# Seven block products instead of eight in the down-projection of a gated MLP layer, their weight sums made by GpSimd during the up-projection

## The chip, the cores and the metric

One core of a Trainium2 chip. The metric is the device time of one execution in microseconds (us), as the median of several runs. An execution with the profiler on gives the trace that all rows below come from.

## The reference, cut to what matters

The kernel computes one layer of a hybrid backbone over 1024 latent tokens of width 1024: an input projection, windowed attention beside a convolution module, an output projection, and a gated MLP. The part at issue is the MLP, in float32:

```python
up = depthwise_conv(h2 @ w_up[l], ffn_conv_w[l], ffn_conv_b[l])   # (1024, 1024) @ (1024, 5632)
gate, val = jnp.split(up, 2, axis=-1)
x = x + g2 * ((jax.nn.silu(gate) * val) @ w_down[l])              # (1024, 2816) @ (2816, 1024)
```

## The kernel before

Every float32 product is made of three matmuls on operands split into a high part (`fp32r`) and a low remainder: high by high, high by low, low by high. ScalarE makes most high parts by a copy, VectorE makes the low ones by a subtraction of two SBUF tensors.

**Up-projection** (2816 hidden features in `FT` = 22 tiles of 128). It already uses Strassen's scheme in Winograd's form: per tile `j` seven products (`PRODUCTS`, L1470), each of 4 blocks x 3 matmuls of 128x512, so 84 matmuls a tile. VectorE's queue is the body at L1856, written out in a fixed order: the weight sums (`w_sums`, L1762, two SBUF inputs), the low parts of the next tile's weights (`split_low`, L1744, two SBUF inputs), five adds that combine products (`add`, L1833: one input in PSUM, one in SBUF), the width-3 convolution's side taps (L1840, L1844, two SBUF tensors) and the product `hid` (L1900, two SBUF tensors). TensorE runs tile `j`'s products 1, 6, 5, 7, 2, 3, 4; product 3 waits for VectorE's add `u4` of the same tile and product 4 for its add `c22`. Weights for later tiles are loaded by SyncE two tiles ahead. Hidden tiles 0 to 19 are stored to HBM (`hid_scratch`), the last two stay in SBUF. GpSimd has nothing to do in this stage.

**Down-projection**. Two halves of 512 output columns; each half sums 22 steps of 128 hidden features over 8 row tiles of 128 tokens, 3 matmuls each (L1517 to L1519). So 2 x 22 x 8 x 3 = 1056 matmuls of 128x512. All eight PSUM banks hold one half. Per step SyncE loads a 256 KB piece of `w_down` into one of two buffers `dn_raw`, ScalarE makes `dnh`, VectorE `ah`, `dnl` (L1852) and `al` (L1854). The hidden tiles come back from HBM as six large copies (L1392), issued from the last tile of the up-projection on as its operands' memory comes free. After each half VectorE multiplies each bank by the gate `g2b` (L1915), GpSimd or VectorE adds the residual `x1` (L1944, L1951, L1919) and the result goes out. The last two steps of a half are merged, so that the banks end one after another, 6 matmuls apart.

```python
def down_product(half, s, kind, t):
    b, c_ = place(half, s, kind), slice(t * P, (t + 1) * P)
    pe.matmul(ps[:, t, :], ah[b][:, 0, c_], dnh[b][:], start=(kind == "first"), stop=False)
    pe.matmul(ps[:, t, :], ah[b][:, 0, c_], dnl[b][:], start=False, stop=False)
    return pe.matmul(ps[:, t, :], al[b][:, 0, c_], dnh[b][:], start=False, stop=(kind == "last"))
```

## Time and profile before

| | |
|---|---|
| median of 3 runs | 1262.68 us (1261.58 to 1265.69) |
| the profiled execution | 1265.57 us, of which 1263.8 us are the span from its first to its last instruction |
| mean granted TensorE clock | 0.968 of full speed |
| TensorE, VectorE, ScalarE, GpSimd busy | 94%, 70%, 41%, 10% of the span |

In the span, attention and the rest before the MLP end near 590 us, the up-projection runs to about 1018 us and the down-projection to the end. Times in the rows are from the span's start. PE is TensorE's matmul, DVE is VectorE, ACT ScalarE, POOL GpSimd, SP SyncE. L1470 is line 1470 of the kernel before. A matmul's shown duration includes its pipeline, so the pace is read from start to start.

### The profile page before, as it was taken

Reading aid. Unit: us, or ns where it says so; the run is one execution under the profiler, and the core shown is the slowest. Engines: PE = TensorE matmul, PEld = TensorE weight load, DVE = VectorE, ACT = ScalarE, POOL = GpSimd, SP = SyncE. Lnnn points to the kernel's source line nnn. Section 1 sums busy time; section 2 is a strip of 40 time slices with the busy share of each in tenths; the row PEclk is TensorE's granted clock in tenths of the full one; section 3 lists DMA queues with packets and bytes.
Section 4 is the critical chain, followed back from the end, with each engine's and each line's share of the span. In section 5 each row is a group of like instructions: output and inputs, shape, how many; then the busy total and the mean of one; then the engine's idle time right before and its main releaser. Section 6 shows DMA issues by size and latency. Waiting matters only on the chain.

```text
span 1263.8 us, 16827 instructions
## 1 busy us (share of the span) xinstructions
PE 1185.3 (94%) x5917; PEld 979.6 (78%) x5917; DVE 882.7 (70%) x1325; ACT 523.3 (41%) x876; POOL 131.2 (10%) x140
## 2 busy tenths in 40 slices
PE   5799999898999879997899999999999999999998
PEld 1378888798978867775688888888888878887887
DVE  0479988689864634356899988888888864456445
ACT  4452356855555653544454444454454321111110
POOL 2100111044552020000000000000000000013001
PEclk9899999989999959998899999999999999999999
DMA  9222555439998005212213322322323273222112
GB/s 380 94 71 88 115 111 114 121 79 262 255 264 209 2 1 171 112 51 67 83 53 99 100 70 80 100 65 84 100 61 105 107 284 135 98 67 92 50 50 83
DMA packets 91014, 143.04 MB, mean 113 GB/s; under 512 B 7114, under 2 KB 60482, under 8 KB 89940
## 3 DMA queue, kind: packets, MB, share of 16 engines
q1 hardware_dynamic: 80292, 104.43, 24.5%
q0 software_dynamic: 9520, 33.75, 12.8%
q10 hardware_dynamic: 1152, 4.19, 0.8%
q8 instruction: 31, 0.51, 0.2%
q14 instruction: 19, 0.16, 0.0%
HBM read 96.22 MB, written 18.87 MB: 91 GB/s over the span
## 4 chain that ended last, share of the span: by engine, by line
PE 53%; DVE 5%; ACT 3%; issue 1%; DMA 1%; DVEq 0%; ACTq 0%
PE ps L1470 31%; PE ps L1517 6%; PE ps L1518 6%; PE ps L1519 6%; PE ps L1440 4%; DMA dn_raw<-in_w_down 1%; ACT h_second L1570 1%; DVE xt L1702 1%; DVE gm L1699 1%; PE ps L1451 1%; ACT gm L1557 0%; ACT h_first L1570 0%; DVE w_op L1744 0%; DVE t_sum L1733 0%; ACT hx L1574 0%
## 5 line engine op out<-in xcount | busy, mean ns | idle before, releaser
L1470 PE MATMUL ps<-t_op,w_op 128*128 128x512 f32 x1056 | 249.4, 392 | 5.8 <-DVE cv L1833 4.7
L1470 PEld LDWEIGHTS ps<-t_op,w_op 128*128 128x128 f32 x1056 | 199.6, 189 | 49.1 <-issue 4.8
L1470 PE MATMUL ps<-hx,w_op 128*128 128x512 f32 x792 | 188.9, 392 | 4.1 <-DVE p_first L1705 3.2
L1470 PEld LDWEIGHTS ps<-hx,w_op 128*128 128x128 f32 x792 | 149.5, 189 | 36.5 <-DVE p_first L1705 3.6
L1577 ACT ACTIVATE w_op<-w_raw 128x512 fp32r<-128x512 f32 x130 | 79.2, 626 | 193.2 <-DVE w_raw L1762 148.4
L1517 PE MATMUL ps<-dnh,ah 128*128 128x512 f32 x352 | 137.3, 390 | 1.3 <-DVE al L1854 1.3
L1518 PE MATMUL ps<-dnl,ah 128*128 128x512 f32 x352 | 137.0, 389 | 0.0
L1519 PE MATMUL ps<-dnh,al 128*128 128x512 f32 x352 | 137.0, 389 | 0.0
L1671 ACT ACTIVATE dnh<-dn_raw 128x512 fp32r<-128x512 f32 x44 | 27.7, 633 | 203.4 <-PE ps L1519 186.0
L1850 DVE TENSOR_SCALAR ah<-hid 128x1024 fp32r (+1 forms) x44 | 31.6, 717 | 101.0 <-PE ps L1519 101.0
L639 PE MATMUL ps<-vraw,pt 128*128 128x64 f32 x608 | 84.4, 287 | 15.8 <-ACT pt L909 15.8
L1744 DVE TENSOR_TENSOR w_op<-w_raw,w_op 128x512 fp32r<-128x512 f32 x132 | 88.9, 688 | 14.2 <-ACT w_op L1577 13.3
L639 PEld LDWEIGHTS ps<-vraw,pt 128*128 128x128 f32 x608 | 80.8, 207 | 20.8 <-ACT pt L909 10.9
L1517 PEld LDWEIGHTS ps<-dnh,ah 128*128 128x128 f32 x352 | 66.1, 188 | 16.3 <-DVE al L1854 2.6
L1440 PE MATMUL ps<-woh,hx 128*128 128x512 f32 x256 | 73.4, 404 | 5.0 <-DVE wol L1691 5.0
L1519 PEld LDWEIGHTS ps<-dnh,al 128*128 128x128 f32 x352 | 66.1, 188 | 13.9
L1518 PEld LDWEIGHTS ps<-dnl,ah 128*128 128x128 f32 x352 | 66.1, 188 | 13.5
L1111 DVE TENSOR_REDUCE scal<-ps 128x1 f32<-128x640 f32 (+1 forms) x64 | 50.2, 785 | 32.9 <-PE ps L612 27.9
L1939 POOL DMA_DIRECT2D x<-x_scratch x1 | 1.0, 1025 | 614.2 <-PE ps L1519 614.2
L859 ACT ACTIVATE p<-ps,scal,msq 128x640 f32<-128x640 f32 (+1 forms) x60 | 51.8, 863 | 26.1 <-DVE scal L1114 23.9
L1440 PEld LDWEIGHTS ps<-woh,hx 128*128 128x128 f32 x256 | 49.0, 195 | 15.6 <-DVE wol L1691 5.3
L909 ACT ACTIVATE pt<-ps 128x512 f32<-128x512 f32 x76 | 44.9, 593 | 37.1 <-PE ps L627 37.1
(265 smaller groups left out, 2228.4 us busy)
## 6 DMA issues: line engine op xcount, KB each, us to landing
w_raw<-in_w_up SPq DMA_DIRECT2D x44, 512.0 KB, 4.7
wm<-in_w_mod SPq DMA_DIRECT2D x32, 512.0 KB, 6.5
sums<-wm POOLq DMA_DIRECT2D x32, 512.0 KB, 8.3
dn_raw<-in_w_down SPq DMA_DIRECT2D x44, 256.0 KB, 2.8
hid_scratch<-hid SPq DMA_DIRECT2D x20, 512.0 KB, 3.1
wm<-in_w_mod SPq DMA_DIRECT2D x8, 1024.0 KB, 20.2
hid<-hid_scratch SPq DMA_DIRECT2D x4, 2048.0 KB, 12.2
conv_y<-u POOLq DMA_DIRECT2D x10, 512.0 KB, 4.5
```

Source lines behind the costliest of these rows:

```text
L639: last = pe.matmul(ps[:, 6, hl * HD:(hl + 1) * HD], pt[:, it % NPT, hl * P:(hl + 1) * P], vraw[:, kts[j], g, :], start=(j == 0 and hl == 0 ...
L859: act.activation(probs(n)[:, hl, 0:w], score_ap(hh, w), ACT.Exp, scale=msq[:, CT + n // NG, GQ * (n % NG) + hl:GQ * (n % NG) + hl + 1], bi ...
L909: act.activation(pt[:, it % NPT, :], ps[:, 4 + it % 2, :], ACT.Copy).then_inc(pt_out, 1)
L1111: dve.reduce_max(s[:, 0, hl:hl + 1], score_ap(hh, w), axis=AX.X, negate=True).then_inc(max_done, 1)
L1440: last = pe.matmul(ps[:, b + hh, :], a, (woh, wol)[lo][:, k, hh * HALF:(hh + 1) * HALF], start=(k == 0 and v == 0 and lo == 0), stop=(k == ...
L1470: last = pe.matmul(bank_of(p, s), w_op[p][w][:, k, :], rows_of(p, k, v), start=(start and k == 0 and w == 0 and v == 0), stop=(k == KH - 1 ...
L1517: pe.matmul(ps[:, t, :], ah[b][:, 0, c_], dnh[b][:], start=(kind == "first"), stop=False)
L1518: pe.matmul(ps[:, t, :], ah[b][:, 0, c_], dnl[b][:], start=False, stop=False)
L1519: return pe.matmul(ps[:, t, :], al[b][:, 0, c_], dnh[b][:], start=False, stop=(kind == "last"))
L1577: act.activation(w_op[p][0][:], w_part(s, p), ACT.Copy).then_inc(up_hi, 1)
L1744: dve.tensor_tensor(out=w_op[p][1][:], in0=w_part(s, p), in1=f(w_op[p][0][:]), op=ALU.subtract).then_inc(up_lo, 1)
L1850: dve.tensor_scalar(ah[b][:], hid[:, bass.ds(k, 1), :], 1.0, None, ALU.mult).then_inc(dn_split, 1)
```

## The change

The down-projection also takes Winograd's form of Strassen's scheme. Output rows (tokens), output columns and the 22 hidden tiles are each cut in two; the hidden tiles pair up as `odd` and `even` slots, 11 pairs (`NK2`). Seven products (`DOWN` = 1, 6, 2, 5, 7, 3, 4), each 11 steps of 4 row tiles x 3 matmuls, take the place of eight. What it needs beside:

- sums of hidden tiles (`down_sum`, 4 x 11 on VectorE, in place), and the high part of the hidden piece now by ScalarE's copy, both operands in three sets of buffers of 512 columns;
- sums of the down-weights, made once by GpSimd while the up-projection runs: 22 chunks, each of two loads of 256 KB, four subtractions of 128x256 on SBUF tensors in a chain, and two stores of 256 KB to the HBM tensor `wd_sum`. Four of the seven products read their weights from there, 77 loads of 256 KB instead of 44 (`load_step`, four buffers). SyncE waits for all chunks before it stores the hidden tile 19 and reloads the hidden tiles;
- the hidden tiles come back as 20 copies of 512 KB, at most three under way (`reload`); the weights' loads 4 to 7 stand between the last of them in SyncE's queue;
- intermediate results kept in SBUF: ScalarE copies product 1 (`p1_all`), VectorE reads the finished products by quarters (`read_quad`), and GpSimd multiplies by the gate and adds the residual for three quarters of the output and for the part of the last quarter that is ready before product 4 (28 operations of 128x512); VectorE's last four additions wait for all 28;
- the buffers' addresses move, and the semaphores of the convolution's normalisation are merged (one count for each engine in place of eleven), with the same order of work.

The diff, cut to its core (indentation reduced):

```diff
+wd_sum = nc.dram_tensor("w_down_sums", (4, FT // 2, P, HALF), F32, kind="Internal").ap()
+wd = [piece(5 + i, f"wd{i}", [P, 2, CTX]) for i in range(2)]
...
+NK2 = FT // 2
...
+DOWN = (1, 6, 2, 5, 7, 3, 4)
+NSTEP = len(DOWN) * NK2
+UPPER = (1, 2, 7, 4)
...
+    def down_at(n):
+        ph, i = divmod(n, NK2)
+        return DOWN[ph], i
...
+    RELOADS = (3, 2, 21, 20, 5, 4, 7, 6, 9, 8, 11, 10, 13, 12, 15, 14, 17, 16, 19, 18)
+    FREED = {5: 6, 9: 5, 13: 7, 17: 4}
...
+    def steps_done(eng, n):
+        if n < 0:
+            eng.wait_ge(prod, product_at({-3: 5, -2: 2, -1: 3}[n], FT - 1))
+        else:
+            eng.wait_ge(dn_mm, n + 1)
...
+        def load_step(n):
+            p, i = down_at(n)
+            if n >= 4:
+                sp.wait_ge(dn_split, 2 * (n - 4) + 2)
+            k = tile_of(2 * i + 1 if p in (1, 5, 6, 7) else 2 * i)
+            if p in (1, 2, 3):
+                src = w_down[0, k * P:(k + 1) * P, (HALF if p == 3 else 0):(D if p == 3 else HALF)]
+            else:
+                src = wd_sum[{5: 0, 7: 1, 4: 2, 6: 3}[p], i]
+            sp.dma_start(dn_raw[n % 4][:], src).then_inc(wo_in[n % 4], 16)
+        def reload(i):
+            slot = RELOADS[i]
+            if slot in FREED:
+                sp.wait_ge(prod, product_at(FREED[slot], FT - 1))
+            if i >= NXT:
+                reloaded(sp, RELOADS[i - NXT])
+            sp.dma_start(hid[:, slot, :], hid_dram[tile_of(slot)]).then_inc(xt_in[i % NXT], 16)
+        sp.wait_ge(wd_out, 32 * 2 * NK2)
+        sp.wait_ge(comb, add_at("u2", FT - 2))
+        for n in range(4):
+            load_step(n)
         sp.wait_ge(hid_done, RING)
-        sp.dma_start(hid_dram[RING - 1], hid[:, FT - 1, :]).then_inc(hid_out[1], 16)
+        sp.dma_start(hid_dram[RING - 1], hid[:, 0, :]).then_inc(hid_out[1], 16)
         sp.wait_ge(up_lo, split_at(4, FT - 1))
...
+        for s in range(2):
+            sp.wait_ge(hid_out[s], 8 * RING)
+        for i in range(16):
+            reload(i)
+        for i in range(16, 20):
+            load_step(i - 12)
+            reload(i)
+        for n in range(8, NSTEP):
...
+        def down_product(n, t):
+            p, i = down_at(n)
+            b, c_ = n % 3, slice(t * P, (t + 1) * P)
+            o = ps[:, (4 if p in UPPER else 0) + t, :]
+            start = i == 0 and p not in (2, 3, 4)
+            pe.matmul(o, ah[b][:, c_], dnh[b][:], start=start, stop=False, skip_group_check=True)
+            pe.matmul(o, ah[b][:, c_], dnl[b][:], start=False, stop=False, skip_group_check=True)
+            return pe.matmul(o, al[b][:, c_], dnh[b][:], start=False, stop=(i == NK2 - 1), skip_group_check=True)
+        for n in range(NSTEP - 1):
+            p, i = down_at(n)
+            pe.wait_ge(dn_split, 2 * n + 2)
+            if i == 0:
+                if p == 1:
+                    pe.wait_ge(c11_out, FT - 1)
+                    pe.wait_ge(comb, add_at("c21", FT - 2))
+                elif p == 6:
+                    pe.wait_ge(c11_out, FT)
+                    pe.wait_ge(comb, add_at("c21", FT - 1))
+                elif p == 2:
+                    pe.wait_ge(p1_copied, 4)
+                else:
+                    pe.wait_ge(quad_read, {5: 4, 7: 8, 3: 12, 4: 16}[p])
+            if n == NSTEP - 2:
+                pe.wait_ge(dn_split, 2 * n + 4)
+            for t in range(TT // 2):
+                last = down_product(n, t)
+                if n == NSTEP - 2:
+                    down_product(n + 1, t).then_inc(bank_mm, 1)
+            if n < NSTEP - 2:
+                last.then_inc(dn_mm, 1)
...
+        def down_high(n):
+            p, i = down_at(n)
+            steps_done(act, n - 3)
+            if p in (3, 5, 6, 7):
+                act.wait_ge(dn_sum, down_sum_at(p, i))
+            else:
+                reloaded(act, 2 * i + 1 if p == 1 else 2 * i)
+            act.activation(ah[n % 3][:], down_rows(p, i), ACT.Copy).then_inc(dn_hi, 1)
+            raw_in(act, n)
+            act.activation(dnh[n % 3][:], dn_raw[n % 4][:], ACT.Copy).then_inc(dn_hi, 1)
...
+        for n in range(3, NSTEP):
+            down_high(n)
+            if n == NK2 + 1:
+                act.wait_ge(dn_mm, NK2)
+                act.wait_ge(side_taps, 4 * FT)
+                for t in range(TT // 2):
+                    act.activation(p1_all[:, t, :], ps[:, 4 + t, :], ACT.Copy).then_inc(p1_copied, 1)
...
+        def down_low(n):
+            for r, (hi, lo) in enumerate(((ah, al), (dnh, dnl))):
+                dve.wait_ge(dn_hi, 2 * n + r + 1)
+                src = dn_raw[n % 4][:] if r else down_rows(*down_at(n))
+                dve.tensor_tensor(out=lo[n % 3][:], in0=src, in1=f(hi[n % 3][:]), op=ALU.subtract).then_inc(dn_split, 1)
+        def down_sum(p, i):
+            odd, even = hid[:, 2 * i + 1, :], hid[:, 2 * i, :]
+            first, second = slice(0, HALF), slice(HALF, T)
...
+            if p == 5:
+                reloaded(dve, 2 * i + 1)
+                reloaded(dve, 2 * i)
+                ins = dve.tensor_tensor(out=odd[:, second], in0=odd[:, second], in1=even[:, second], op=ALU.add)
+            elif p == 6:
+                dve.wait_ge(dn_split, 2 * i + 2)
+                ins = dve.tensor_tensor(out=odd[:, first], in0=odd[:, second], in1=odd[:, first], op=ALU.subtract)
+            elif p == 3:
+                dve.wait_ge(dn_split, 2 * (2 * NK2 + i) + 2)
+                ins = dve.tensor_tensor(out=even[:, first], in0=even[:, first], in1=odd[:, first], op=ALU.subtract)
+            else:
+                dve.wait_ge(dn_split, 2 * (3 * NK2 + i) + 2)
+                ins = dve.tensor_tensor(out=odd[:, second], in0=even[:, second], in1=odd[:, first], op=ALU.subtract)
+            ins.then_inc(dn_sum, 1)
...
+        def read_quad(p, t):
...
+            acc = ps[:, (4 if p in UPPER else 0) + t, :]
+            if p == 6:
+                dve.wait_ge(p1_copied, t + 1)
+                ins = dve.tensor_tensor(out=u2_all[:, t, :], in0=acc, in1=p1_all[:, t, :], op=ALU.add)
+            elif p == 2:
+                ins = dve.tensor_tensor(out=gout[0][:, t, :], in0=acc, in1=g2b[:, 0:HALF], op=ALU.mult)
+            elif p == 5:
+                ins = dve.tensor_tensor(out=u4_all[:, t, :], in0=acc, in1=u2_all[:, t, :], op=ALU.add)
+            elif p == 7:
+                ins = dve.tensor_tensor(out=u4_all[:, t, :], in0=acc, in1=u4_all[:, t, :], op=ALU.add)
+            else:
+                dve.wait_ge(stored[0], 16 * 4)
+                ins = dve.tensor_tensor(out=gout[0][:, t, :], in0=acc, in1=u2_all[:, t, :], op=ALU.add)
+            ins.then_inc(quad_read, 1)
+        for n in range(3, NSTEP):
+            p, i = down_at(n)
+            if p == 6:
+                if i == 0:
+                    down_sum(6, 0)
+                if i + 1 < NK2:
+                    down_sum(6, i + 1)
+            down_low(n)
+            if p == 1:
+                down_sum(5, i - 3)
+                if i == NK2 - 1:
+                    for last_i in range(NK2 - 3, NK2):
+                        down_sum(5, last_i)
+            elif p == 2:
+                down_sum(3, i)
+            elif p == 5:
+                down_sum(7, i)
+            before = {2: 6, 5: 2, 7: 5, 3: 7, 4: 3}.get(p)
+            if before and i in (1, 3, 5, 7):
+                read_quad(before, i // 2)
+        for t in range(TT // 2):
+            dve.wait_ge(bank_mm, t + 1)
+            dve.wait_ge(quad_read, 20 + 2 * t)
+            if t == 0:
+                dve.wait_ge(stored[1], 16 * 4)
+            dve.tensor_tensor(out=gout[1][:, t, :], in0=ps[:, 4 + t, :], in1=g2b[:, 0:HALF], op=ALU.mult).then_inc(quad_read, 1)
+            dve.wait_ge(quad_read, 20 + 2 * t + 1)
+            dve.wait_ge(pool_step, POOL_STEPS)
+            dve.tensor_tensor(out=gout[1][:, t, :], in0=gout[1][:, t, :], in1=p1_all[:, t, :], op=ALU.add).then_inc(quad_read, 1)
...
+        pool.wait_ge(t_lo, 4)
+        pool.wait_ge(t_sum_done, 4 * (TT // 2))
+        chunk = 0
+        for i in range(NK2):
+            for c0 in range(0, HALF, CTX):
+                if chunk:
+                    pool.wait_ge(wd_out, 32 * chunk)
+                for r in range(2):
+                    k = tile_of(2 * i + 1 - r)
+                    src = w_down[0, k * P:(k + 1) * P, :].rearrange("p (g c) -> p g c", g=2)[:, :, c0:c0 + CTX]
+                    pool.dma_start(wd[r][:], src).then_inc(wd_in, 16)
+                pool.wait_ge(wd_in, 32 * (chunk + 1))
+                b11, b12, b21, b22 = wd[0][:, 0, :], wd[0][:, 1, :], wd[1][:, 0, :], wd[1][:, 1, :]
+                for n, (o, a, b) in enumerate(((b11, b12, b11), (b12, b22, b12), (b22, b22, b11), (b21, b21, b22))):
+                    if chunk or n:
+                        pool.wait_ge(wd_step, 4 * chunk + n)
+                    pool.tensor_tensor(out=o, in0=a, in1=b, op=ALU.subtract).then_inc(wd_step, 1)
+                pool.wait_ge(wd_step, 4 * chunk + 4)
+                for r in range(2):
+                    pool.dma_start(wd_sum[2 * r:2 * r + 2, i, :, c0:c0 + CTX].rearrange("g p c -> p g c"), wd[r][:]).then_inc(wd_out, 16)
+                chunk += 1
+        steps = [0]
...
+        def step(out, a, b, op):
+            if steps[0]:
+                pool.wait_ge(pool_step, steps[0])
+            pool.tensor_tensor(out=out, in0=a, in1=b, op=op).then_inc(pool_step, 1)
+            steps[0] += 1
...
+        pool.wait_ge(prod, product_at(4, FT - 1))
+        load_quad(0, 0, 0)
+        load_quad(1, 1, 1)
+        g2 = [g2b[:, 0:HALF], g2b[:, HALF:D]]
+        pool.wait_ge(xq_in[0], 16)
+        for t in range(TT // 2):
+            pool.wait_ge(quad_read, 4 + t + 1)
+            step(gout[0][:, t, :], gout[0][:, t, :], xq[0][:, t, :], ALU.add)
+            store(t, 0, 0, gout[0][:, t, :])
+        load_quad(0, 0, 1)
+        pool.wait_ge(xq_in[1], 16)
+        for t in range(TT // 2):
+            pool.wait_ge(quad_read, 12 + t + 1)
+            step(gout[1][:, t, :], u4_all[:, t, :], g2[1], ALU.mult)
+            step(gout[1][:, t, :], gout[1][:, t, :], xq[1][:, t, :], ALU.add)
+            store(t, 1, 1, gout[1][:, t, :])
+        load_quad(1, 1, 0)
+        pool.wait_ge(xq_in[0], 32)
+        for t in range(TT // 2):
+            pool.wait_ge(quad_read, 16 + t + 1)
+            step(gout[0][:, t, :], gout[0][:, t, :], g2[1], ALU.mult)
+            step(gout[0][:, t, :], gout[0][:, t, :], xq[0][:, t, :], ALU.add)
+            store(t, 0, 1, gout[0][:, t, :])
+        pool.wait_ge(xq_in[1], 32)
+        for t in range(TT // 2):
+            step(p1_all[:, t, :], u2_all[:, t, :], g2[0], ALU.mult)
+            step(p1_all[:, t, :], p1_all[:, t, :], xq[1][:, t, :], ALU.add)
+        pool.wait_ge(stored[0], 16 * 8)
+        pool.wait_ge(stored[1], 16 * 4)
```

## Rows read from the trace of the kernel before

**Rows 1.** The page, part 1: busy us (share of the span) xinstructions.
```profile
PE 1185.3 (94%) x5917; PEld 979.6 (78%) x5917; DVE 882.7 (70%) x1325; ACT 523.3 (41%) x876; POOL 131.2 (10%) x140
```

**Rows 2.** Busy time in two stretches: up-projection, start of the down-projection.
```profile
700.00:800.00 100.00, 100.00 (x443) 82.81 (x442) 87.71 (x118) 42.80 (x60) 0.00 (x0) 1.00 0.30 93
1016.00:1030.00 14.00, 13.76 (x61) 11.06 (x61) 12.41 (x14) 4.65 (x5) 0.00 (x0) 1.00 1.03 408
```

**Rows 3.** The chain that ended last: start us, us, engine, work.
```profile
611.76 0.92 DVE t_op L1792
...
634.43 381.11 PE ps L1470 x1680
...
1259.93 0.70 DVE gout L1915
```

**Rows 4.** Timeline of PE in the up-projection: start us, us, line, work.
```profile
819.53 5.60 PE L1470 MATMUL ps<-hx,w_op 128*128 128x512 f32 x24
824.97 2.88 PE L1470 MATMUL ps<-t_op,w_op 128*128 128x512 f32 x12
```

**Rows 5.** Groups by line, down-projection: out<-in, count, busy us, mean ns.
```profile
L1517 PE MATMUL ps<-dnh,ah 128*128 128x512 f32 x352 | 137.3, 390 | 1.3 <-DVE al L1854 1.3
```

**Rows 6.** Timeline of VectorE over one up-projection tile: brackets: idle before, releaser.
```profile
817.08 0.69 DVE L1833 TENSOR_TENSOR u<-ps,u 128x512 f32<-128x512 f32 x1 [0.59 <-PE ps L1470]
...
820.34 0.68 DVE L1833 TENSOR_TENSOR cv<-ps,u 128x512 f32<-128x512 f32 x1
...
823.60 0.69 DVE L1744 TENSOR_TENSOR w_op<-w_raw,w_op 128x512 fp32r<-128x512 f32 x1 [0.50 <-ACT w_op L1577]
...
827.17 1.28 DVE L1840 SCALAR_TENSOR_TENSOR y<-cg,scal,y 128x1023 f32<-128x1023 f32 x1 [0.65 <-ACT y L1657]
```

**Rows 7.** Groups by line and shape on GpSimd: count, busy us, mean ns.
```profile
L1944 POOL TENSOR_TENSOR gout<-gout,x 128x512 f32<-128x512 f32 x8 | 10.5, 1310 | 67.5 <-DVE gout L1915 67.3
L474 POOL TENSOR_TENSOR cacc<-cacc,rstd 128x1024 f32<-128x1024 f32 x4 | 9.2, 2339 | 43.0 <-DVE rstd L1140 43.0
...
L1946 POOL DMA_DIRECT2D out_latent<-gout x8 | 4.7, 592 | 2.4 <-POOL gout L1944 2.4
```

**Rows 8.** Timeline of VectorE before and in the first drain.
```profile
1123.68 0.69 DVE L1852 TENSOR_TENSOR dnl<-dn_raw,dnh 128x512 fp32r<-128x512 f32 x1
1124.29 1.22 DVE L1854 TENSOR_TENSOR al<-hid,ah 128x1024 fp32r<-128x1024 f32 x1
...
1136.56 0.69 DVE L1915 TENSOR_TENSOR gout<-ps,g2b 128x512 f32<-128x512 f32 x1 [0.67 <-PE ps L1519]
...
1140.48 2.09 DVE L1852 TENSOR_TENSOR dnl<-dn_raw,dnh 128x512 fp32r<-128x512 f32 x1
1142.49 2.79 DVE L1854 TENSOR_TENSOR al<-hid,ah 128x1024 fp32r<-128x1024 f32 x1
```

**Rows 9.** Timeline of GpSimd in the first drain.
```profile
1136.12 1.30 POOL L1944 TENSOR_TENSOR gout<-gout,x 128x512 f32<-128x512 f32 x1
...
1140.71 1.31 POOL L1944 TENSOR_TENSOR gout<-gout,x 128x512 f32<-128x512 f32 x1
1142.31 0.56 POOL L1946 DMA_DIRECT2D out_latent<-gout  x1 [0.30 <-POOL gout L1944]
1142.89 1.30 POOL L1944 TENSOR_TENSOR gout<-gout,x 128x512 f32<-128x512 f32 x1
```

**Rows 10.** SyncE's DMA issues at the end of the up-projection: start us, us, line, copy.
```profile
1002.39 8.10 SPq L1392 DMA_DIRECT2D hid<-hid_scratch  x5
```

**Rows 11.** DMA issues: size, median us to landing.
```profile
sums<-wm POOLq DMA_DIRECT2D x32, 512.0 KB, 8.3
dn_raw<-in_w_down SPq DMA_DIRECT2D x44, 256.0 KB, 2.8
hid_scratch<-hid SPq DMA_DIRECT2D x20, 512.0 KB, 3.1
...
out_latent<-gout POOLq DMA_DIRECT2D x8, 256.0 KB, 2.4
```

More of the change, by code:

```diff
@@ L1318, in build @@
             kept = lambda t: slice(0, KT) if t < TT // 2 else slice(KH, KT)
-            def down_steps(eng, body):
-                for half in range(2):
-                    n0 = half * FT
-                    for n, k in enumerate((RING, 0, 1, RING + 1)):
-                        body(n0 + n, k, half, n % 2, ("first", "peeled", "loop", "loop")[n])
-                    with eng.Fori(2, FT - 5, 2) as i:
-                        for s in range(2):
-                            body(i + (n0 + 2 + s), i + s, half, s, "loop")
-                    for s in range(2):
-                        body(n0 + FT - 2 + s, FT - 4 + s, half, s, "last" if s else "next")
@@ L1664, in body @@
                                 split_high(4, j + 1, 1 - s)
+                    if last:
+                        down_high(2)
                     act.wait_ge(side_taps, 4 * j + 2)
                     act.activation(y[:, 0, :], y[:, 0, :], ACT.Silu).then_inc(mid_tap, 1)
-                def down_high(n, k, half, s, kind):
-                    act.wait_ge(dn_in[s], 8 * (n - s) + 16)
-                    wait_step_done(act, n, half, kind)
-                    act.activation(dnh[place(half, s, kind)][:], dn_raw[s][:], ACT.Copy).then_inc(dn_hi, 1)
-                def down(n, k, half, s, kind):
-                    if not (isinstance(n, int) and n < 2):
-                        down_high(n, k, half, s, kind)
+                def down_high(n):
[8 more added lines that the diff above has]
+                    act.activation(dnh[n % 3][:], dn_raw[n % 4][:], ACT.Copy).then_inc(dn_hi, 1)
                 body(0, 0, first=True)
@@ L1908, in _ @@
                 body(FT - 1, 1, last=True)
-                def drain(half):
-                    for t in range(TT):
-                        dve.wait_ge(bank_mm, half * TT + t + 1)
-                        if half and t == 0:
-                            dve.wait_ge(stored, 16 * TT)
-                        dve.tensor_tensor(out=gout[:, t, :], in0=ps[:, t, :], in1=g2b[:, half * HALF:(half + 1) * HALF],
-                                          op=ALU.mult).then_inc(bank_out, 1)
-                        if half and t % 2:
-                            dve.wait_ge(bank_out, TT + t + 1)
-                            dve.tensor_tensor(out=gout[:, t, :], in0=gout[:, t, :], in1=x1[:, t, HALF:D], op=ALU.add).then_inc(odd_done, 1)
@@ L1921, in down @@
-                def down(n, k, half, s, kind):
-                    if isinstance(n, int) and n < 2:
-                        return
-                    if isinstance(n, int) and n == 3:
-                        dve.wait_ge(hid_done, FT)
-                    if isinstance(n, int) and n == 4:
-                        dve.wait_ge(hid_in[1], 16 * 5)
-                    down_low(n, k, half, s, kind)
-                    if half and kind == "first":
-                        drain(0)
-                down_steps(dve, down)
@@ L1947, in _ @@
-                pool.wait_ge(stored, TT * 16)
-                for t in range(0, TT, 2):
-                    v = gout[:, t, :]
-                    pool.wait_ge(bank_out, TT + t + 1)
-                    pool.tensor_tensor(out=v, in0=v, in1=x1[:, t, HALF:D], op=ALU.add).then_inc(res_done, 1)
+                pool.wait_ge(t_lo, 4)
[19 more added lines that the diff above has]
+                        chunk += 1
@@ new lines, in store @@
+                def store(t, rows_half, cols_half, src):
+                    pool.wait_ge(pool_step, steps[0])
+                    r0 = (rows_half * (TT // 2) + t) * P
+                    pool.dma_start(out[0, r0:r0 + P, cols_half * HALF:(cols_half + 1) * HALF], src).then_inc(stored[rows_half], 16)
+                pool.wait_ge(prod, product_at(4, FT - 1))
[3 more added lines that the diff above has]
+                pool.wait_ge(xq_in[0], 16)
```

229 lines of the change are left out of this document (82 added, 147 removed).

## The prediction

> **What bounds the kernel now.** I began with the page's busy shares: TensorE 94%, VectorE 70%, GpSimd 10% [rows 1]. The stretches say more: in the middle of the up-projection TensorE is busy without a break at a granted clock of 1.00, VectorE is busy 87.71 of 100 us, GpSimd not at all [rows 2]. The chain of waits agrees: from 634 us on it runs through 1680 matmuls without another engine in between, and it ends in the last drain on VectorE [rows 3]. So both stages of the MLP are set by the number of matmuls and their pace. The pace is read between two starts: (824.97 - 819.53) / 24 = 0.2267 us [rows 4]. One up-projection tile, 84 matmuls, takes 19.04 us, and the 1056 matmuls of the down-projection 239.4 us; there they show 1.3 us of waiting in 352 of them [rows 5].
>
> The second thing to see is how little room VectorE has beside that. Over a tile it waits 0.59 us for TensorE, and 0.50 and 0.65 us for ScalarE [rows 6]. The waits for ScalarE belong to the order of its own queue and stay when it is late; only what it waits for TensorE is room, some 0.8 us a tile with the short ones. A delay goes on to TensorE when the add c22, which begins at 820.34 and takes 0.68 us [rows 6], comes after product 4 wants to begin at 824.97 [rows 4]: VectorE can be 4.0 us late, once, and not in every tile.
>
> **What is taken away.** Seven products of 11 steps x 4 row tiles x 3 are 924 matmuls, 132 fewer: 132 x 0.2267 = 29.9 us. The shapes are the same, so I take the same pace.
>
> **What GpSimd's sums do to VectorE.** This is the term that decides. 22 chunks x 4 subtractions of 128x256, both inputs in SBUF. The trace has GpSimd's 128x512 at 1.310 us and its 128x1024 at 2.339 us [rows 7], 2.01 ns an element, so 128x256 is 1.310 - 256 x 0.00201 = 0.80 us, and 88 of them 70 us. In the first drain of today's kernel the two engines meet. A VectorE subtraction of 128x512 takes 0.69 us while GpSimd is idle and 2.09 us beside an addition of GpSimd of 1.31 us; one of 128x1024 takes 1.22 us and then 2.79 us beside one of 1.30 us [rows 8, 9]. VectorE loses 1.40 and 1.57 us, all of GpSimd's duration and a little more. GpSimd keeps its 1.30. The drain's multiplication, with one input in PSUM, keeps its 0.69 us while GpSimd works [rows 8, 9].
>
> The page "SBUF — State Buffer" of the Trainium skill, section "SBUF: two separate sides", has a rule for it: a GpSimd operation and a VectorE operation with two SBUF inputs need the same pair of ports, whichever starts first holds it for the whole instruction, and the other one waits. The trace agrees (2.09 us against 0.69). By the rule with every one of the 88 operations meeting such an instruction, the loss would be 70 us less the room of 16 us, 54 us, and the kernel would come out near 1295 us.
>
> In a tile VectorE has 16 operations of two SBUF tensors (13.5 of its 18.2 us) and five adds with one input in PSUM. I replayed one chunk's four operations over that order: each goes in at the end of the operation in hand, the next is ready 0.30 us after the one before [rows 9], and where an add on PSUM or a wait for ScalarE lies beside it the loss is smaller. Started among the side taps, four two-input instructions in a row are hit, 3.1 us; started just before the third weight sum, a part is hidden by the adds c12 and c21 and by the wait of 0.65 us, 1.2 us. Over all starting points, weighted by duration, it is 2.0 us, and with a tenth for the excess seen above 2.2 us a chunk: 22 x 2.2 = 48 us.
>
> The room against it: a chunk takes two issues of 0.59 us [rows 7], a landing of 2.8 us, two more issues and a landing of 2.4 us [rows 11], four operations with gaps of 0.30 us and some waiting for VectorE, 5.3 us, and 0.6 us of semaphores: 13.5 us, an estimate. 22 of them are 297 us, 15 tiles of 20 us, 12 us of room, and the 4 us that VectorE may be late: 16. Left over: 48 - 16 = 32 us on TensorE's chain. Bounds: 1.25 us a chunk gives 11 us, 3.4 us a chunk gives 59.
>
> **SyncE's queue behind it.** SyncE waits for all 44 stores before the weights' first loads, the store of hidden tile 19 and all reloads. GpSimd may begin when the low parts of the first sums are done, about 612.7 us [rows 3], so its chain ends near 910 us; the reloads begin today at 1002.39 [rows 10]. At 13.5 us a chunk this wait costs nothing; above (1034 - 613) / 22 = 19 us a chunk (with the 32 us of delay) each further microsecond costs 22.
>
> **The start of the down-projection.** The weights' load 4 goes out only after 13 reloads have landed. At today's 408 GB/s in that stretch [rows 2] 512 KB take 1.3 us, 13 of them 17 us, so it goes out about 1020 us and is needed at about 1027: hidden. At half that rate it is some 9 us late. VectorE still has the last tile's taps to do when step 1 starts, about as today. I take 1 us, bounds 0 and 9. In the steady state a step is 12 x 0.2267 = 2.72 us; VectorE needs two subtractions and mostly one sum, 0.69 us each [rows 8], and a quarter of a drain every second step: 2.3 us. It is covered, but by little; were it not, each step would cost the difference, 77 times.
>
> **GpSimd in the down-projection.** 28 operations of 1.31 us [rows 7] are 37 us. In the middle products three buffers take up the delays: 1 us, bounds 0 and 3. The end is different. Product 3's last quarter is read at step 7 of product 4, about 16 us after product 4 begins. GpSimd then does two operations and a store, and only then the eight operations on `p1_all`, each 1.31 + 0.30 us [rows 7, 9]: ready 33 us after product 4 began. TensorE ends after 11 x 2.72 = 29.9 us, and VectorE's last addition would be done 1.4 us later (two operations of 0.7, as the chain's last multiplication [rows 3]). As the first of the four additions waits for all of GpSimd's work, seven operations are then left, 4.5 us: 37.8 instead of 31.3, so 6.5 us. Bounds: 0 and 9.
>
> **The sum.** -29.9 + 32 + 1 + 1 + 6.5 = +10.6 us. The profiled execution took 1265.57 us (span 1263.8 and 1.8 around it), so 1276.2 on its scale; the median of the runs lies 2.9 us lower, 1262.68, which gives 1273.3. I forecast 1273 us.
>
> **Rivals.**
> *VectorE swallows it, and the kernel is faster.* For it: 12 us of 100 are idle on VectorE [rows 2], TensorE does not look at VectorE for 4 us, and ScalarE's waits could shrink further than in my replay. Against it: nearly all its idle time is those waits. If a chunk costs less than 16 / 22 = 0.74 us nothing is lost above: 1262.7 - 29.9 + 8.5 = 1241 us. The kernel is not slower up to the point where 22 c - 16 = 21.4, so c = 1.7 us a chunk; my 2.2 lies on the other side by a quarter.
> *The two balance.* c between about 1.5 and 1.9 us: 1259 to 1266 us.
> *GpSimd's chain is too long.* With landings as the 8.3 us of its accumulating copies [rows 11] a chunk is over 20 us. At 20.5 us SyncE lets the reloads go 31 us too late, and TensorE stands at the start of the down-projection: 1304 us. Against it: plain copies of this size land in 2.4 and 2.8 us.
>
> **How the numbers follow.** Slower with VectorE as the bound 0.55, chain too long 0.07, balance 0.13, faster 0.25. From this: slower by over 0.3% (3.8 us, about what a measurement tells from no change) 0.62, within it 0.13, faster 0.25. The likeliest case alone: 1267 to 1290. The bounds of all terms together give 1244 to 1312; leaving out a tenth on either side, 1248 to 1294.
>
> **What would show it.** Right: in the stretch 640 to 910 us TensorE shows gaps before products 3 and 4, released by VectorE's adds; a tile takes 20.5 to 22 us there and 19.0 after GpSimd has ended; VectorE's weight sums and splits have means well above 0.69 us; its adds on PSUM do not. GpSimd ends near 940 us, long before SyncE asks. In the down-projection 924 matmuls at 0.2267 us, and at the end VectorE's additions wait for GpSimd. Wrong: if tiles stay at 19.0 us while GpSimd works, the meeting of the two engines is cheaper than in the drain, and 1241 holds. If TensorE stands for tens of microseconds near 1035 us, GpSimd's chain was the bound. If VectorE's operations are lengthened in the down-projection's middle, its cover of 0.4 us a step was too thin, and the kernel is slower still.

## The result, and the profile after

The changed kernel takes 1255.31 us (median of 13 executions), the kernel before 1261.58 us (13 executions on the same chip): a ratio of 0.9945, 95% interval 0.9925 to 0.9965. It is faster by 0.55%, some 7 us. One execution of 3500.9 us stands apart from the other twelve (1249.01 to 1260.04) and is left out of the ratio. The forecast was 1273 us and slower; the time lies in the range of 1248 to 1294, on the other side of the kernel before.

The profiled execution took 1252.35 us, with a span of 1250.5. Part 1 of its page, against [rows 1]:

```profile
PE 1155.2 (92%) x5785; PEld 951.6 (76%) x5785; DVE 951.7 (76%) x1399; ACT 580.6 (46%) x990; POOL 326.6 (26%) x339
```

132 matmuls fewer, and 69 us more of busy VectorE. The table splits the two spans at the first matmul of the up-projection and the first of the down-projection, read from the timeline of TensorE (before, then after):

```profile
582.41 2.91 PE L1470 MATMUL ps<-hx,w_op 128*128 128x512 f32 x12
1018.09 0.39 PE L1517 MATMUL ps<-dnh,ah 128*128 128x512 f32 x1
```

```profile
576.36 2.91 PE L1484 MATMUL ps<-hx,w_op 128*128 128x512 f32 x12
1019.83 0.39 PE L1534 MATMUL ps<-dnh,ah 128*128 128x512 f32 x1
```

| us | before | after | difference |
|---|---|---|---|
| start of the up-projection | 582.41 | 576.36 | -6.05 |
| up-projection | 435.68 | 443.47 | +7.79 |
| down-projection to the end | 245.7 | 230.7 | -15.0 |
| span | 1263.8 | 1250.5 | -13.3 |

The first line is not put down to the change: the profiled executions of the runs below do the same work up to there, and their up-projections start anywhere from 568.5 to 584.0 us. What is left for the change is the sum of the other two lines, -7.2 us. The ratio of the timed runs says the same; 13.3 us would lie outside its interval.

**Up-projection.** TensorE's waits, grouped by what ended them (us in total, times, longest), before and then after, from 570 to 645 us:

```profile
PE ps L1470 <- DVE cv L1833: 4.7, 2, 4.4
```

```profile
PE ps L1484 <- DVE cv L1855: 6.4, 1, 6.4
...
PE ps L1484 <- DVE u L1855: 2.9, 1, 2.9
```

and after, from 645 us to the end of the stage:

```profile
PE ps L1484 <- DVE u L1855: 0.6, 2, 0.3
PE ps L1484 <- DVE cv L1855: 0.5, 2, 0.3
```

So most of the loss sits in the first two tiles, where TensorE already waited for VectorE before the change (4.7 us; 9.3 after). The start of product 1 of tile 2 gives the split, before and then after:

```profile
637.29 2.88 PE L1470 MATMUL ps<-hx,w_op 128*128 128x512 f32 x12
```

```profile
636.01 2.88 PE L1484 MATMUL ps<-hx,w_op 128*128 128x512 f32 x12
```

Counted from the start of the stage that is 54.88 and 59.65 us. The first two tiles lose 4.8 of the 7.8 us, the other twenty 3.0. Most of these keep 19.04 us, as from one of these starts to the next:

```profile
646.89 5.60 PE L1484 MATMUL ps<-hx,w_op 128*128 128x512 f32 x24
...
665.93 5.60 PE L1484 MATMUL ps<-hx,w_op 128*128 128x512 f32 x24
```

The window of 100 us shown in [rows 2] now reads (busy us of PE, PEld, DVE, ACT, POOL, then clock, DMA share, GB/s):

```profile
700.00:800.00 100.00, 100.00 (x442) 82.55 (x441) 94.40 (x114) 41.12 (x60) 50.94 (x56) 1.00 0.48 153
```

GpSimd works half the time, VectorE is busy 94.40 us instead of 87.71, and TensorE stays at 100. Where VectorE's time went is seen in its groups from 645 to 925 us, GpSimd's working time (count | busy us, mean ns | idle before, and what ended it). Before:

```profile
L1744 DVE TENSOR_TENSOR w_op<-w_raw,w_op 128x512 fp32r<-128x512 f32 x89 | 60.0, 688 | 10.7 <-ACT w_op L1577 10.6
...
L1840 DVE SCALAR_TENSOR_TENSOR y<-cg,scal,y 128x1023 f32<-128x1023 f32 x15 | 19.3, 1284 | 8.9 <-ACT y L1657 8.9
...
L1833 DVE TENSOR_TENSOR u<-ps,u 128x512 f32<-128x512 f32 x15 | 10.4, 692 | 6.2 <-PE ps L1470 5.9
...
L1858 DVE TENSOR_SCALAR scal<-ffs 128x8 f32 x15 | 2.5, 164 | 0.0
```

After:

```profile
L1766 DVE TENSOR_TENSOR w_op<-w_raw,w_op 128x512 fp32r<-128x512 f32 x88 | 71.8, 830 | 6.6 <-ACT w_op L1589 5.7
...
L1862 DVE SCALAR_TENSOR_TENSOR y<-cg,scal,y 128x1023 f32<-128x1023 f32 x14 | 20.5, 1464 | 2.8 <-ACT y L1669 2.7
...
L1855 DVE TENSOR_TENSOR u<-ps,u 128x512 f32<-128x512 f32 x15 | 10.4, 691 | 1.2
...
L1897 DVE TENSOR_SCALAR scal<-ffs 128x8 f32 x15 | 4.6, 307 | 0.0
```

VectorE's waits for TensorE in the same stretch (us in total, times, longest), before and then after:

```profile
DVE u L1833 <- PE ps L1470: 6.1, 13, 0.6
...
DVE cg L1833 <- PE ps L1470: 0.9, 6, 0.2
```

```profile
DVE u L1855 <- PE ps L1484: 0.2, 1, 0.2
```

Read both columns. The means of operations with two SBUF inputs rise (688 to 830 ns, 1284 to 1464), and so does that of `scal`, a small copy with one input in SBUF (164 to 307). Those of the adds on PSUM do not (692, 691). Over all groups the rise, mean by mean times count, is 25 us. And the idle time shrinks: waits for ScalarE from 10.6 to 5.7 and from 8.9 to 2.7 us, and for TensorE by 6.8. That is 17.9 us, which took up most of the 25.

GpSimd's side, one chunk (start, us), and below it VectorE beside it:

```profile
700.32 3.27 POOL L2017 TENSOR_TENSOR wd<-wd,wd 128x256 f32<-128x256 f32 x2
703.67 0.74 POOL L2017 TENSOR_TENSOR wd<-wd 128x256 f32<-128x256 f32 x1
```

```profile
699.68 1.64 DVE L1866 SCALAR_TENSOR_TENSOR y<-cv,scal,y 128x1023 f32<-128x1023 f32 x1
701.36 1.64 DVE L1939 TENSOR_TENSOR hid<-y 128x1024 f32<-128x1024 f32 x1
702.92 0.70 DVE L1897 TENSOR_SCALAR scal<-ffs 128x8 f32 x1
703.74 0.69 DVE L1855 TENSOR_TENSOR u<-ps,p_odd 128x512 f32<-128x512 f32 x1
```

The last subtraction, beside an add on PSUM, takes 0.74 us. The two before it take 1.6 us each, VectorE's two long operations beside them lose some 0.4 us each, and `scal` takes 0.70 us instead of 0.16: both engines pay. Over all 88, GpSimd's groups mean 1067 and 1207 ns, 100 us together where 88 x 0.74 would be 65.

**Start of the down-projection.** SyncE's queue (start, us), GpSimd's loads of the residual, and TensorE:

```profile
1004.13 26.72 SPq L1421 DMA_DIRECT2D hid<-hid_scratch  x16
1030.90 0.43 SPq L1413 DMA_DIRECT2D dn_raw<-in_w_down  x1
```

```profile
1020.29 1.53 POOL L2029 DMA_DIRECT2D xq<-x_scratch  x2 [93.41 <-PE ps L1484]
```

```profile
1038.97 0.79 PE L1534 MATMUL ps<-dnh,ah 128*128 128x512 f32 x1 [5.92 <-DVE dnl L1873]
1039.56 0.63 PE L1535 MATMUL ps<-dnl,ah 128*128 128x512 f32 x1
1039.99 0.63 PE L1536 MATMUL ps<-dnh,al 128*128 128x512 f32 x1
```

Load 4 leaves at 1030.90 instead of about 1020, as forecast, and TensorE stands 5.92 us. The starts after that are 0.43 us apart, not 0.227, for some ten matmuls: the lower of TensorE's two clocks, 1.2 GHz instead of 2.4. In stretches of 20 us (columns as in the window above) the granted clock is 0.90 and 0.93 of the higher one, and the DMA engines, busy 0.96 of the first stretch, move 368 GB/s, less than the 408 of [rows 2]:

```profile
1020.00:1040.00 20.00, 12.53 (x51) 9.34 (x51) 12.84 (x17) 7.01 (x11) 1.53 (x2) 0.90 0.96 368
1040.00:1060.00 20.00, 20.00 (x83) 16.40 (x82) 16.05 (x26) 8.11 (x15) 0.00 (x0) 0.93 0.46 159
```

The chain of waits ends the same wait with the load of `dn_raw`, which took 6.64 us to land where [rows 11] has 2.8:

```profile
1026.17 1.30 DVE y L1866
1030.90 6.64 DMA dn_raw<-in_w_down
```

**The end.** VectorE's last splits and its first addition, and TensorE's wait between them:

```profile
1232.40 1.78 DVE L1873 TENSOR_TENSOR dnl<-dn_raw,dnh 128x512 fp32r<-128x512 f32 x1
...
1242.83 0.69 DVE L1997 TENSOR_TENSOR gout<-gout,p_all 128x512 f32<-128x512 f32 x1 [1.53 <-POOL p_all L2034]
```

```profile
1237.67 0.77 PE L1534 MATMUL ps<-dnh,ah 128*128 128x512 f32 x1 [3.40 <-DVE dnl L1873]
```

The splits take 1.78 us where [rows 8] has 0.69 beside an idle GpSimd; TensorE waits 3.40 us for them at 1237.67, runs seven matmuls at the slow pace behind that, and then the additions wait 1.53 us for GpSimd.

### The profile page after: what moved, and what is told of

Its sections match the earlier page's. It is cut to its first block, busy times and chain, and to the rows that moved or that the text cites. A ratio compares the mean times of both kernels' runs of the same rounds, so it can differ in the third digit from the quotient of the medians.

```text
span 1250.5 us, 16742 instructions
## 1 busy us (share of the span) xinstructions
PE 1155.2 (92%) x5785; PEld 951.6 (76%) x5785; DVE 951.7 (76%) x1399; ACT 580.6 (46%) x990; POOL 326.6 (26%) x339
## 4 chain that ended last, share of the span: by engine, by line
PE 46%; DVE 8%; ACT 3%; issue 3%; POOL 1%; DMA 1%; DVEq 0%; ACTq 0%; POOLq 0%
PE ps L1484 27%; PE ps L1534 5%; PE ps L1536 5%; PE ps L1535 5%; PE ps L1454 4%; DVE w_op L1766 1%; DVE y L1866 1%; POOL p_all L2034 1%; ACT h_second L1582 1%; DVE y L1862 1%; DVE xt L1724 1%; DVE gm L1721 1%; PE ps L1465 1%; DVE w_raw L1784 1%; DMA dn_raw<-in_w_down 1%
## 5 line engine op out<-in xcount | busy, mean ns | idle before, releaser
L1534 PE MATMUL ps<-dnh,ah 128*128 128x512 f32 x308 | 121.8, 396 | 10.9 <-DVE dnl L1873 10.9
L1535 PE MATMUL ps<-dnl,ah 128*128 128x512 f32 x308 | 121.2, 393 | 0.0
L1536 PE MATMUL ps<-dnh,al 128*128 128x512 f32 x308 | 121.0, 393 | 0.0
L1766 DVE TENSOR_TENSOR w_op<-w_raw,w_op 128x512 fp32r<-128x512 f32 x132 | 102.4, 791 | 9.3 <-ACT w_op L1589 7.2
L1689 ACT ACTIVATE ah<-hid 128x512 fp32r<-128x512 f32 x77 | 48.6, 632 | 113.0 <-PE ps L1536 104.6
L2011 POOL DMA_DIRECT2D wd<-in_w_down x44 | 32.0, 730 | 228.6 <-DVE h_first L1755 158.3
L1873 DVE TENSOR_TENSOR al<-hid,ah 128x512 fp32r<-128x512 f32 x77 | 63.6, 826 | 35.4 <-ACT ah L1689 34.5
L1873 DVE TENSOR_TENSOR dnl<-dn_raw,dnh 128x512 fp32r<-128x512 f32 x77 | 68.0, 883 | 7.2 <-ACT dnh L1691 7.0
L1536 PEld LDWEIGHTS ps<-dnh,al 128*128 128x128 f32 x308 | 58.6, 190 | 12.5
L2017 POOL TENSOR_TENSOR wd<-wd 128x256 f32<-128x256 f32 x44 | 47.0, 1067 | 80.0 <-DMA wd<-in_w_down 78.3
```

Source lines behind the costliest of these rows:

```text
L1534: pe.matmul(o, ah[b][:, c_], dnh[b][:], start=start, stop=False, skip_group_check=True)
L1535: pe.matmul(o, ah[b][:, c_], dnl[b][:], start=False, stop=False, skip_group_check=True)
L1536: return pe.matmul(o, al[b][:, c_], dnh[b][:], start=False, stop=(i == NK2 - 1), skip_group_check=True)
L1689: act.activation(ah[n % 3][:], down_rows(p, i), ACT.Copy).then_inc(dn_hi, 1)
L1766: dve.tensor_tensor(out=w_op[p][1][:], in0=w_part(s, p), in1=f(w_op[p][0][:]), op=ALU.subtract).then_inc(up_lo, 1)
L1873: dve.tensor_tensor(out=lo[n % 3][:], in0=src, in1=f(hi[n % 3][:]), op=ALU.subtract).then_inc(dn_split, 1)
```

## The experiments

Each ratio is to the kernel before, run on the same chip together with it. "Down" is the time from the first matmul of the down-projection to the end of the span, 230.7 us after the change, and "up" the up-projection, 443.47 us.

**1. The subtractions left out, their DMAs kept.** The kernel then multiplies by plain weights in place of the sums.

```diff
-    for n, (o, a, b) in enumerate(((b11, b12, b11), (b12, b22, b12), (b22, b22, b11), (b21, b21, b22))):
...
-        pool.tensor_tensor(out=o, in0=a, in1=b, op=ALU.subtract).then_inc(wd_step, 1)
...
```

> The changed kernel without GpSimd's 88 subtractions; its loads and stores stay, so the down-weights' sums are plain weights. Theory A (GpSimd's subtractions hold VectorE's second input, and TensorE pays for part of it): from the first up-projection product to the first down-projection product 443.5 us fall to 435.7 as before, 1247.5 us. Rival B (VectorE's waits pay for all of it; the 7.8 us come from the added transfers or from another start of the stage): nothing changes, 1255 us.

1246.41 us, ratio 0.9894 [0.9864, 0.9924]. Up is 435.70 us, that of before (435.68), down 231.3. VectorE's group is back as well:

```profile
L1766 DVE TENSOR_TENSOR w_op<-w_raw,w_op 128x512 fp32r<-128x512 f32 x90 | 60.7, 688 | 10.7 <-ACT w_op L1589 10.3
```

So the subtractions make all of the 7.8 us; the 44 loads, the 44 stores and the moved addresses make nothing.

**2. In six chunks every subtraction three times** (done, undone, done again: 48 more).

```diff
-    pool.tensor_tensor(out=o, in0=a, in1=b, op=ALU.subtract).then_inc(wd_step, 1)
+    for again in range(3 if chunk < 6 else 1):
...
+        op = ALU.add if again == 1 and n >= 2 else ALU.subtract
+        pool.tensor_tensor(out=o, in0=a, in1=b, op=op).then_inc(wd_step, 1)
```

> The first 6 of 22 chunks do each subtraction three times (subtract, undo, subtract), 48 more operations of 128x256 on GpSimd. A: VectorE's waits are nearly used up, so 48 x 0.33 us = 16 us more on VectorE of which about 12 reach TensorE, 1267 us (1263 to 1272). B: there is still room on VectorE, 1255 to 1258 us.

1270.24 us, 1.0069 [1.0043, 1.0095]: slower than before. Up grows by another 14.7 us, to 458.15; 14.7 / 48 = 0.31 us of TensorE's time for each further operation. TensorE's waits in the stage:

```profile
PE ps L1484 <- DVE cv L1855: 11.4, 10, 6.8
PE ps L1484 <- DVE u L1855: 8.8, 8, 2.3
```

Eighteen waits, 20.2 us together: with VectorE's room used up, the price reaches TensorE. The 0.31 is what reached TensorE; VectorE's own loss was not taken from this run.

**3. The kernel before with the sums alone** (its eight products kept, the chunks made and not used, the semaphores merged as in the change).

```diff
+    for i in range(NK2):
+        for c0 in range(0, HALF, CTX):
...
+    sp.wait_ge(wd_out, 32 * 2 * NK2)
     load_step(0, RING, 0, 0)
```

> The kernel before, with GpSimd's chunks added to its up-projection (sums stored and not used) and the merged semaphores; the down-projection is that of before. A: 8 us slower than before, 1269 us. B: within 2 us of before, 1262 us.

1268.43 us, 1.0078 [1.0045, 1.0110]. Up 446.69, +11.0; down 246.0 as before. The cost belongs to the sums and not to the seven products. The growth is larger than in the change or in any run below that leaves the sums in their place (up 443.3 to 445.2); why, no run shows.

**4. The sums begin after product 1 of tile 2**, past the two tiles in which TensorE waits for VectorE anyway.

```diff
     pool.wait_ge(t_sum_done, 4 * (TT // 2))
+    pool.wait_ge(prod, product_at(1, 2))
```

> The changed kernel, GpSimd's chunks beginning only when product 1 of tile 2 is done. A: of the 7.8 us the 4.7 us lost in the first two tiles, where VectorE is on the chain, come back: 1250.5 us. B: 1255 us.

1252.38 us, 0.9928 [0.9902, 0.9954]. Up 441.12, 2.4 us less than in the change. Product 1 of tile 2:

```profile
628.75 2.88 PE L1484 MATMUL ps<-hx,w_op 128*128 128x512 f32 x12
```

The stage begins at 573.80, so this is 54.95 us behind it: all of the 4.8 us lost in the first two tiles came back, and the long wait there is 4.5 us again. But the later tiles, into which the first two chunks moved, now lose 5.4 us instead of 3.0 and show eight short waits of 0.4 us at most. Runs 8 and 10, with the same edit, agree: nothing lost in the first two tiles and 4.5 us in the later ones, against 2.9 to 4.2 in the runs without it. Down is 233.2, as the wait at its start grew to 8.7 us. The intervals overlap, so the time is not told apart from that of the change.

**5. The residual loaded after product 1 of the down-projection.**

```diff
-    pool.wait_ge(prod, product_at(4, FT - 1))
+    pool.wait_ge(dn_mm, NK2)
     load_quad(0, 0, 0)
```

> The changed kernel, GpSimd's two 1 MB loads of the residual put off from the end of the up-projection until product 1 of the down-projection is done. Theory S (the stall of 5.9 us before step 4 is want of DMA bandwidth; 2 MB at 400 GB/s are 5 us): the stall goes and with it 2 us at half clock, 1248 us. Rival Q (the stall is the place of load 4 behind 16 reloads in the queue): 1255 us.

1246.33 us, 0.9874 [0.9833, 0.9915]. Down is 224.5, 6.2 us less. TensorE and SyncE's queue:

```profile
1038.63 0.50 PE L1534 MATMUL ps<-dnh,ah 128*128 128x512 f32 x1 [1.53 <-DVE dnl L1873]
```

```profile
1008.14 23.24 SPq L1421 DMA_DIRECT2D hid<-hid_scratch  x16
```

The 16 reloads take 23.24 us instead of 26.72, the wait is 1.53 instead of 5.92, and the window of 20 us behind it shows a clock of 1.00 instead of 0.93. GpSimd's 2 MB had competed with the reloads that SyncE waits for. The interval lies below that of the change.

**6. Load 4 earlier in SyncE's queue**, between reloads 10 and 11 instead of after 16; loads 5 to 7 likewise.

```diff
-    for i in range(16):
-        reload(i)
-    for i in range(16, 20):
-        load_step(i - 12)
+    for i in range(20):
+        if i in (10, 14, 16, 18):
+            load_step({10: 4, 14: 5, 16: 6, 18: 7}[i])
         reload(i)
```

> The changed kernel, SyncE's weight loads 4 to 7 moved forward among the reloads (load 4 before the 11th reload instead of after the 16th). S: the transfers stay as many, so the wait only moves to reloads or later loads, 1252 to 1255 us. Q: load 4 goes out 10 us earlier and the stall is gone, 1247 us.

1251.61 us, 0.9920 [0.9891, 0.9949]. The wait falls to 2.02 us and down to 227.9, with the 2 MB where they were: both the place in the queue and the 2 MB count. The time itself is not told apart from that of the change. Part of the gain was given back at the end: the span ended 7.2 us after the last matmul, against 5.6, since GpSimd's last operations had not come forward.

**7. GpSimd's eight operations on `p1_all` ahead of product 3's quarters** (their loop moved up, `POOL_STEPS` 20).

```diff
+    for t in range(TT // 2):
+        step(p1_all[:, t, :], u2_all[:, t, :], g2[0], ALU.mult)
+        step(p1_all[:, t, :], p1_all[:, t, :], xq[1][:, t, :], ALU.add)
...
-    for t in range(TT // 2):
-        step(p1_all[:, t, :], u2_all[:, t, :], g2[0], ALU.mult)
-        step(p1_all[:, t, :], p1_all[:, t, :], xq[1][:, t, :], ALU.add)
```

> The changed kernel, GpSimd's eight operations on p1_all before the last quarter of product 3 instead of behind it; VectorE's last additions wait for 20 of its operations instead of 28. Theory T (the end pays 6.5 us: 3.4 of TensorE waiting for VectorE beside GpSimd, 1.3 at half clock, 1.8 of additions waiting): 1249 us. Rival (the meetings of GpSimd and VectorE move into product 4 and stall it there instead): 1253 to 1256 us.

1252.90 us, 0.9945 [0.9917, 0.9973]: nothing gained. The additions no longer wait, but product 4 has six waits of TensorE of 0.2 to 2.2 us, and the down-projection from its first to its last matmul takes 3.9 us longer. The meetings moved with the operations.

**8. Edits 4 to 7 together.**

> All four moves together: sums from tile 2 on, residual loads after product 1, weight loads earlier, GpSimd's p1_all operations earlier. If the losses are separate and A, S and T hold: -4.7, -8 and -6, 1237 us. If they overlap or the rivals hold: 1245 to 1255 us.

1246.77 us, 0.9892 [0.9857, 0.9928]. Up 440.28, down 224.4. The gains did not add up; edit 5 alone has the same time. TensorE's waits at the start of the down-projection are 3.7 us together, with edit 5 alone 3.1.

**9. The four multiplications of `p1_all` by the gate on VectorE**, in product 7.

```diff
+    if p == 7 and i in (2, 4, 6, 8):
+        t = i // 2 - 1
+        dve.tensor_tensor(out=p1_all[:, t, :], in0=u2_all[:, t, :], in1=g2b[:, 0:HALF], op=ALU.mult).then_inc(dn_sum, 1)
...
-    step(p1_all[:, t, :], u2_all[:, t, :], g2[0], ALU.mult)
+    pool.wait_ge(dn_sum, 4 * NK2 + t + 1)
```

> The changed kernel, with the four multiplications of product 4's residual part by the gate taken from GpSimd and made by VectorE during product 7, where it has no sums to make; VectorE's last additions wait for 24 operations of GpSimd. Theory T2 (the end pays for GpSimd's work behind product 3, and only work taken from GpSimd, not work moved earlier on it, gives it back): TensorE's wait before the last steps falls from 3.4 us to about 1 and the additions wait no more, the down-projection with its end 5 us shorter than the 230.7 us of the changed kernel, 1250 us. Rival: VectorE is late in product 7 or the wait moves, less than 2 us, 1253 to 1256 us.

1252.24 us, 0.9948 [0.9922, 0.9974]: nothing gained. The additions at the end wait for nothing, down is 1.4 us shorter, but the wait before the last steps stays:

```profile
1232.56 0.69 PE L1534 MATMUL ps<-dnh,ah 128*128 128x512 f32 x1 [3.37 <-DVE dnl L1873]
```

GpSimd's four remaining additions take 6.34 us from 1225.52 on, in the time of the last two steps' splits.

**10. Edits 4, 5 and 9 together.**

> The changed kernel with the sums from tile 2 on (2.4 us in the trace of that run), the residual loads after product 1 (6.2 us) and the gate's four multiplications on VectorE (5 us by T2). If these are separate: 1255 - 13.5 = 1242 us. If the start of the down-projection takes back what the later sums give: 1245 us.

1246.68 us, 0.9895 [0.9851, 0.9940]. Up 440.2, down 227.4, with 3.4 us of waiting at its start. No better than edit 5.

**11. As 9, and GpSimd's four additions only after VectorE's last split.**

```diff
+    pool.wait_ge(dn_split, 2 * NSTEP)
     for t in range(TT // 2):
         pool.wait_ge(dn_sum, 4 * NK2 + t + 1)
```

> The gate on VectorE as in the run with the four multiplications there, and in addition GpSimd's four additions on p1_all wait until VectorE has split the last step of product 4. Theory M (what TensorE waits for before the last steps is the meetings of these additions with VectorE's subtractions of 128x512): four subtractions keep 0.69 us instead of 1.75 to 2.25, so about 4.3 us come back: the wait of 3.4 us before the last step and the 1.3 us at half clock behind it are gone, and from the first matmul of the down-projection to the end it takes 224.5 us instead of 229.2, median about 1247.5 us. GpSimd's additions, 1.3 us each, then end some 5.5 us after the last split, before VectorE asks for the fourth. Rival R (the wait is VectorE's own order, and the meetings only happen to lie beside it): the wait stays near 3 us, 228 to 229 us, median 1251 to 1252 us.

1252.04 us, 0.9923 [0.9894, 0.9952]; down 227.0, with 5.4 us of waiting at its start. TensorE's wait before the last steps is gone, as the meetings say. The median is not what they said: 3.0 us came back as a wait of the first addition, for all four of GpSimd's and not for its own, which my expectation had overlooked.

**12. Edits 5 and 11 together.**

> The same, with GpSimd's loads of the residual after product 1. Theory M: the two gains add up, as they lie 190 us apart: 224.5 us from the first matmul of the down-projection to the end with the loads moved, less 1.4 for the gate, less 4.7 for the additions, so 218.5 us, and a median of 1246.3 - 6 = 1240 us. Rival R: 223 us and 1245 to 1246 us, no better than with the loads moved alone.

1246.61 us, 0.9877 [0.9843, 0.9911]; down 223.3. VectorE at the end:

```profile
1231.68 0.69 DVE L1873 TENSOR_TENSOR al<-hid,ah 128x512 fp32r<-128x512 f32 x1 [0.77 <-ACT ah L1689]
1232.29 0.68 DVE L1873 TENSOR_TENSOR dnl<-dn_raw,dnh 128x512 fp32r<-128x512 f32 x1
...
1238.80 0.69 DVE L2001 TENSOR_TENSOR gout<-gout,p_all 128x512 f32<-128x512 f32 x1 [3.02 <-POOL p_all L2038]
```

The splits are back at 0.69 and 0.68 us, and TensorE has no wait there. The one addition waits 3.02 us for GpSimd's fourth. To let each addition wait for its own was not tried. Edits 5 and 12 have the lowest ratios, some 1.2% faster than the kernel before; with these intervals they are not told apart from each other, nor from 8 and 10.

## Why the prediction was wrong

**The matmuls taken away** were right: 924, at 0.2267 us where nothing waits, 29.9 us less.

**The step that failed is "What GpSimd's sums do to VectorE"**, with +32 us forecast and +7.8 measured. The mechanism was right: run 1 shows that the subtractions cause all of it, run 3 that they cause it in the kernel before as well, and adds on PSUM keep their length. Both of its sizes, the price and the room, were off, and with them the direction.

The larger error is the price: 2.2 us a chunk forecast, 25 us in 19 chunks (645 to 925 us at 14.8 us each) measured, 1.3 us, or 0.33 us for each of four subtractions. Run 2, with the room gone, gives 0.31. I had taken the price from two meetings in the first drain, where VectorE lost 1.40 and 1.57 us to operations of 1.31 us [rows 8, 9], and carried it over in proportion, with GpSimd keeping its own length. At 128x256 it does not. It took 100 us for 65 us of work, so it lost 35, and VectorE lost some 29 (22 x 1.3): the two share the loss. A meeting of the two, GpSimd above:

```profile
639.66 1.71 POOL L2017 TENSOR_TENSOR wd<-wd 128x256 f32<-128x256 f32 x1
```

```profile
640.69 1.23 DVE L1766 TENSOR_TENSOR w_op<-w_raw,w_op 128x512 fp32r<-128x512 f32 x1
```

The split loses 0.54 us (0.69 without a meeting); carried over, the price was 0.80 and a tenth, 0.88. Even at 128x512, at the end of the kernel, VectorE loses 1.09 us a meeting (1.78 against 0.69), not 1.40. The Trainium skill's page "SBUF — State Buffer", section "SBUF: two separate sides", says that whichever engine starts first holds the ports for its whole instruction while the other waits. The runs agree that operations with two inputs in SBUF lose and adds on PSUM do not (830 against 691 ns), and that either engine can be the loser. They also show a loss with one input in SBUF, that of `scal` (0.70 against 0.16 us), which I had not counted. What I made of the rule, the whole duration lost by VectorE each time, would be 65 us for the 88, and the runs show 29.

The smaller error is the room, 16 us forecast. I wrote that VectorE's waits for ScalarE "belong to the order of its own queue and stay when it is late". They shrank by 11.1 us, since ScalarE, which was not late, had its operands ready: what the rival *VectorE swallows it* had named as possible. With the 6.8 us for TensorE that is 17.9 us in 280; scaled to 22 chunks (325 us) 20.8, and with the 4 us that VectorE may be late about 25. The room that I did count was taken too high: 0.8 us a tile, where the waits for TensorE before are 7.0 us in 280, 0.48 a tile. So 29 less 25 is 4 us, near the 3.0 that the twenty later tiles lose; the other 4.8 lie in the first two, where TensorE waits for VectorE anyway. Runs 4, 8 and 10 show that the sums made there cause these 4.8: with none of them there, they are gone. That the later tiles' room is as good as used up is argued from run 2 and from the one to two us that the chunks moved there cost. The 25 us of room is an estimate.

With 1.3 us a chunk the prediction's own formula, 22 c - 16, gives 12.6 us and a time of 1254 us. That this is so near 1255 is luck: the 12.6 are 4.8 too many, and the start of the down-projection has 7 too few. It had named 1.7 us as the point that decides. What was missing was the price at this size, which no row of before showed. (Two figures of the working are slightly off, without weight: 16 / 22 is 0.73, not 0.74, and 37.8 at the end takes 4.8 us for the seven operations, not 4.5.) The prediction's sign of being wrong came, as far as it goes: most tiles take 19.04 us while GpSimd works. The 1241 us that it tied to this did not come, for the first two tiles and the start of the down-projection.

**SyncE's queue behind the sums** was right: chunks of 14.8 us (13.5 forecast) end at 926.9, and SyncE asks at 990.48.

**The start of the down-projection** was 8.2 us (the wait of 5.92, two of 1.08 and 0.47 and 2.0 for the matmuls at the lower clock, less 1.3 of before) instead of 1, inside the bounds of 0 and 9. I had priced 13 reloads at the full rate, and had seen no other traffic. Load 4 stands behind 16, which took 26.7 us to issue, and GpSimd's 2 MB of residual, issued at 1020.29, fell into them. Run 5 shows this. Run 6 shows that load 4's place in the queue alone brings the wait down as well, and in run 8 the two together leave no less waiting than run 5 does: they are two ways to one gain.

**The middle** was 1 us by forecast and none: between about 1040 and 1237 us TensorE doesn't wait. **The end** has the size forecast, about 6.5 us, in another make-up, so that the size is luck. I had put all of it into the additions' wait for GpSimd. That is 1.53 us; the rest is the wait of 3.40 us and the slow matmuls after it, from splits lengthened by the same GpSimd operations. Runs 7 and 9 moved operations and left that wait or its like; runs 11 and 12 took the meetings away, and it was gone.

The errors were -24 us in the up-projection, +7 at the start and -1 in the middle: 18 us together, from 1273 to 1255.

## What to carry to other kernels

When a second engine is put to work beside a busy one, measure what one meeting of the two costs at the size in question, since the price carried over from a larger operation was 1.7 times too high here. As room, count all the waits of the engine that will be late, those for engines that stay on time included, and look for the stretches where it has none, as there every meeting is paid. Transfers started at a change of stage compete with the burst that the next stage waits for: the residual's loads could go 34 us later here, counted from the first matmul of the down-projection, at no cost.
